# A fused decoder step: four small tasks of the heads moved to slots where others already stand

## The chip, the cores and the metric

The kernel runs on one core of a Trainium2 chip. Its engines are TensorE (PE in the rows, with its weight loads as PEld), VectorE (DVE), ScalarE (ACT), GpSimd (POOL) and SyncE (SP), which issues most of the transfers. The metric is the time of one execution on the device, in microseconds (us). Lower is better.

## The reference

One layer of a decoder is computed for 512 prompt tokens and 8 sample tokens (520 columns in all), in float32. The parts that matter here are the eight heads of two groups: differential attention, and a gated linear recurrence with a 128x128 state per head.

```python
z = rms_norm(x, norm_mix) @ w_in              # 2048 x 7168: q, k, v of attention; q, f, i, g of the recurrence
q, k = rotary(rms_norm(q)), rotary(rms_norm(k))
p = softmax(q k^T * scale, causal)            # two maps of 64 dimensions per head
o_att = (p[0] - lam * p[1]) @ v
# recurrence, per chunk: b = cumsum(log f)
a = tril((q exp(b)) (k exp(-b))^T)            # inner products within a chunk
o_rnn = a @ v + (q exp(b)) @ S
S = exp(b_last) * S + (k exp(b_last - b))^T @ v   # scaled keys times values
x = x + concat(norm(o_att), norm(o_rnn) * silu(g)) @ w_out
# then a convolutional feed-forward part and a per-layer input embedding
```

## The kernel before

Activations lie transposed: 128 features on the partitions, 520 tokens in the columns. Every large product takes a 128x1024 block of weights (a chunk) from memory. ScalarE rounds it into `w_hi` (line 1101), VectorE subtracts to get the rest, `w_lo` (`low`, line 1488), and TensorE runs five matmuls for each of the chunk's eight 128x128 tiles (lines 926 to 930): `w_hi` with the high and the low part of the activations, `w_lo` with the high part. Chunk buffers are two, so ScalarE's rounding of a chunk waits until TensorE is done with the chunk two before it.

The heads run in steps. In one step TensorE makes the 14 chunks of `w_in` for head h (q, k, v, f, i, r, g), and between them the small tasks of head h's attention and of head h-1's recurrence. The first step (head 0) has attention alone, seven steps have both (the loop over h from 1 to 7), and the last step has recurrence alone, beside chunks of `w_out`.

The step is cut into 28 slots (`HALVES`). A slot of TensorE is half a chunk, four tiles, and after it come the small tasks that the tables `ATTENTION` and `RECURRENCE` put there. Each of the engines walks through the same slots in the same order: in each even slot ScalarE makes `w_hi` and VectorE `w_lo` of the next chunk, then each does its own part of the slot's small tasks (function `small` of each engine). So a table entry orders the work on TensorE, ScalarE and VectorE at once, and an engine that waits for something in a slot holds back what stands behind it on that engine.

The small tasks write to two scratch tiles in PSUM, `scratch0` and `scratch1`, in turn: the first name in the table's order takes `scratch0`, the second `scratch1`, and so on (`Scratch.place`). Before a task, TensorE waits until the task before last, which had the same tile, has been read (semaphore `free`; function `task` of the tensor block). Names to follow:

- `ssq_q`, `ssq_k`, `ssq_r` (line 727): sums of squares for a norm. ScalarE takes Ln of the sum (which frees the scratch tile), then Exp, into `rr`, with a table load before each of the two. VectorE multiplies by it (`sq_sum<-z_q`, line 1525), and rotates.
- `kh_nat` (line 719, in: `r_kh`): the scaled keys are turned, four transposes, and ScalarE copies them.
- `upd` (line 829): products of turned keys and values. VectorE makes the states of the four blocks of it (lines 1625 and 1628), which frees the tile.
- `intra` (line 824): 40 inner products of 32x32. VectorE clips and masks them.
- `score0` to `score3` (line 769), `w0` to `w3` (line 719, in: `wgt`): scores of four blocks of queries, then their weights turned. ScalarE copies the turned weights. VectorE's last step for block i (`late_score`, line 1582, out: `wgt`) stands one slot after `score` i.

Of the kernel before, what the change touches and what calls it, by code (L numbers as in the profile page):

```python
# [96 lines left out]
    6: ["ssq_q"], 10: ["ssq_k"],  # L97
# [3 lines left out]
}  # L101
RECURRENCE = {
    0: ["att_out"], 1: ["ssq_a"], 3: ["i_nat"], 7: ["kh_nat"], 9: ["upd"], 11: ["intra"], 14: ["rnn"], 16: ["s_upd"], 18: ["s_rnn"], 19: ["s_rnn_turn"], 20: ["ssq_r"],
}
HALVES = 2 * HEAD_CHUNKS
ROTATE_AT = {8: "rot_q", 12: "rot_k"}
# [1923 lines left out]
```

## Time and profile before

| | |
|---|---|
| median of 3 runs | 2841.12 us (2840.48 to 2841.3) |
| the profiled execution | 2838.44 us |
| its span, first to last instruction | 2836.7 us |
| TensorE busy | 2799.5 us, 99% of the span |
| VectorE busy | 1516.2 us, 53% |
| ScalarE busy | 1034.1 us, 36% |

The span starts with some 30 us in which the inputs arrive and are turned; the heads run to about 980 us, and `w_out`, the feed-forward part and the embedding fill the rest. A row of a timeline gives the start in us from the span's start, the length in us, engine, line, operation, what it writes and reads, how often, and in brackets how long the engine was idle before it and what ended that. Matmuls overlap, so the length of one is more than the distance to the next. A step of the loop takes 105.3 us, and the seven of them look alike. The fourth head, from 353 to 458 us, is shown.

### The profile page before, as it was taken

How to read it: one execution, taken by the hardware profiler on the slowest of the kernel's cores; microseconds unless marked ns; L12 is line 12 of the kernel's file. 1: busy time of each engine (PE TensorE's matmuls, PEld its weight loads, DVE VectorE, ACT ScalarE, POOL GpSimd, SP SyncE). 2: the span in 40 equal slices, each digit the busy share in tenths (PEclk: the TensorE clock that was granted, in tenths of full speed). 3: DMA queues.
4: the chain of work that ended last, by engine and by line, in shares of the span. 5: the costliest groups of instructions: out<-in, count | busy, mean ns of one | idle time of the engine just before them, and what ended most of it. 6: DMA issues, size and time to landing. Idle time of an engine off the chain costs nothing.

```text
span 2836.7 us, 53314 instructions
## 1 busy us (share of the span) xinstructions
PE 2799.5 (99%) x20395; PEld 2580.4 (91%) x20395; DVE 1516.2 (53%) x2547; ACT 1034.1 (36%) x1450; POOL 20.0 (1%) x19
## 2 busy tenths in 40 slices
PE   6999999999999999999999999999999999999998
PEld 5898889889889998999999999999999999999998
DVE  5565565565566455445544545544455444465444
ACT  4455455455456233222332223322223222244322
POOL 2000000000000000000000000000000000000000
PEclk9999999999999999999999999999999999999999
DMA  5343343343345332332333332333323333233332
GB/s 195 104 122 112 103 120 109 102 124 105 106 126 188 114 91 82 91 93 80 92 103 90 89 90 86 94 95 89 93 82 94 95 93 92 84 92 90 108 108 84
DMA packets 547904, 291.37 MB, mean 103 GB/s; under 512 B 15848, under 2 KB 538914, under 8 KB 547786
## 3 DMA queue, kind: packets, MB, share of 16 engines
q1 hardware_dynamic: 516762, 268.49, 32.6%
q10 hardware_dynamic: 31040, 21.46, 2.4%
q8 instruction: 72, 1.18, 0.2%
q14 instruction: 30, 0.25, 0.0%
HBM read 268.44 MB, written 21.63 MB: 102 GB/s over the span
## 4 chain that ended last, share of the span: by engine, by line
PE 93%; DVE 3%; ACT 2%; issue 1%; SPq 1%; DMA 0%; ACTq 0%; DVEq 0%
PE product L926 28%; PE product L930 14%; PE product L928 14%; PE product L927 14%; PE product L929 14%; PE scratch L719 2%; PE scratch L727 1%; DVE w_lo L1488 1%; ACT w_hi L1101 1%; ACT score L1112 1%; PE scratch L808 1%; DVE act L1747 1%; PE scratch L769 1%; DVE s_state L1641 1%; PE scratch L824 0%
## 5 line engine op out<-in xcount | busy, mean ns | idle before, releaser
L926 PE MATMUL product<-act,w_hi 128*128 128x512 f32 x2816 | 1144.2, 406 | 10.4 <-DVE act L1747 9.6
L1488 DVE TENSOR_TENSOR w_lo<-w_raw,w_hi 128x1024 fp32r<-128x1024 f32 (+1 forms) x496 | 594.7, 1199 | 536.2 <-ACT w_hi L1101 536.0
L1101 ACT ACTIVATE w_hi<-w_raw 128x1024 fp32r<-128x1024 f32 (+1 forms) x496 | 514.6, 1038 | 1002.3 <-PE product L930 950.1
L930 PE MATMUL product<-act,w_lo 128*128 128x264 f32 x2816 | 805.9, 286 | 0.0
L928 PE MATMUL product<-act,w_hi 128*128 128x264 f32 x2816 | 801.5, 285 | 0.0
L927 PE MATMUL product<-act,w_hi 128*128 128x264 f32 x2816 | 800.1, 284 | 0.0
L929 PE MATMUL product<-act,w_lo 128*128 128x256 f32 x2816 | 792.6, 281 | 0.0
L928 PEld LDWEIGHTS product<-act,w_hi 128*128 128x128 f32 x2816 | 530.6, 188 | 127.6
L926 PEld LDWEIGHTS product<-act,w_hi 128*128 128x128 f32 x2816 | 533.4, 189 | 34.3 <-issue 24.0
L927 PEld LDWEIGHTS product<-act,w_hi 128*128 128x128 f32 x2816 | 533.4, 189 | 1.0
L930 PEld LDWEIGHTS product<-act,w_lo 128*128 128x128 f32 x2816 | 532.5, 189 | 0.0
L929 PEld LDWEIGHTS product<-act,w_lo 128*128 128x128 f32 x2816 | 530.2, 188 | 0.0
L926 PE MATMUL product<-u,w_hi 128*128 128x512 f32 x704 | 278.8, 396 | 0.0
L1501 DVE TENSOR_TENSOR low_part<-product,R 128x256 f32<-128x256 f32 x160 | 67.6, 422 | 319.8 <-PE product L930 312.4
L928 PE MATMUL product<-u,w_hi 128*128 128x264 f32 x704 | 200.0, 284 | 0.0
L927 PE MATMUL product<-u,w_hi 128*128 128x264 f32 x704 | 199.6, 284 | 0.0
L930 PE MATMUL product<-u,w_lo 128*128 128x264 f32 x704 | 199.1, 283 | 0.0
L929 PE MATMUL product<-u,w_lo 128*128 128x256 f32 x704 | 196.9, 280 | 0.0
L928 PEld LDWEIGHTS product<-u,w_hi 128*128 128x128 f32 x704 | 132.1, 188 | 31.8
L1509 DVE TENSOR_TENSOR xT<-product,xT 128x520 f32 (+1 forms) x96 | 67.1, 699 | 149.0 <-PE product L930 149.0
L930 PEld LDWEIGHTS product<-u,w_lo 128*128 128x128 f32 x704 | 132.7, 188 | 0.0
L926 PEld LDWEIGHTS product<-u,w_hi 128*128 128x128 f32 x704 | 132.2, 188 | 0.4 <-DVE w_lo L1488 0.3
(250 smaller groups left out, 2256.7 us busy)
## 6 DMA issues: line engine op xcount, KB each, us to landing
w_raw<-in_w_in SPq DMA_DIRECT2D x112, 512.0 KB, 3.9
w_raw<-in_w_gate SPq DMA_DIRECT2D x88, 512.0 KB, 3.8
w_raw<-in_w_up SPq DMA_DIRECT2D x88, 512.0 KB, 3.8
w_raw<-in_w_down SPq DMA_DIRECT2D x64, 384.0 KB, 3.3
w_raw<-in_w_down SPq DMA_DIRECT2D x64, 320.0 KB, 3.1
w_raw<-in_w_out SPq DMA_DIRECT2D x32, 512.0 KB, 4.1
w_raw<-in_w_ple_gate SPq DMA_DIRECT2D x32, 384.0 KB, 3.3
k_pages<-in_cache_k SPq DMA_DIRECT2D x128, 64.0 KB, 2.5
```

The lines of the kernel that those rows point to most:

```text
L719: return pe.transpose(out, in_, ident[0:n, 0:n])
L727: mm = pe.matmul(M[b][:, half, 0:TH], lhsT, rhs[:, half * TH:(half + 1) * TH], start=True, stop=True)
L769: mm = pe.matmul(M[b][:, m_, 0:w], q_rot[rows, i * P:(i + 1) * P], k_rot[rows, 0:w], start=True, stop=True)
L926: pe.matmul(both, hi, x[:, k, :, 0:TA], start=begin, stop=False)
L927: pe.matmul(far, hi, x[:, k, 1, TA:T], start=begin, stop=False)
L928: pe.matmul(far, hi, x[:, k, 0, TA:T], start=False, stop=False)
L929: pe.matmul(near, lo, x[:, k, 1, 0:TA], start=False, stop=end)
L930: mm = pe.matmul(far, lo, x[:, k, 1, TA:T], start=False, stop=end)
L1101: act.activation(w_hi[:, slot, 0:n, :], w_raw[:, slot, 0:n, :], ACT.Copy).then_inc(w_hi_ready, 1)
L1488: dve.tensor_tensor(flat(w_lo[:, slot, 0:n, :]), flat(w_raw[:, slot, 0:n, :]), flat(w_hi[:, slot, 0:n, :]).bitcast(F32), ALU.subtract).the ...
L1501: dve.tensor_tensor(low_part[:, :], low_sums(G[g]), R[:, 0:TA], ALU.mult).then_inc(g_low[g], 1)
L1509: dve.tensor_tensor(x, high_sums(G[g]), x, ALU.add).then_inc(g_low[g], 1)
```

## The change

Four entries of the two tables move. `kh_nat` goes from slot 7 to 6, ahead of `ssq_q`. `upd` goes from slot 9 to 10 and `intra` from 11 to 10, both ahead of `ssq_k`. `w2` goes from slot 22 to 21, ahead of `score3`.

```diff
-    21: ["score3"], 22: ["w2"], 24: ["w3", "s_out"], 25: ["s_turn"],
+    21: ["w2", "score3"], 24: ["w3", "s_out"], 25: ["s_turn"],
...
-    0: ["att_out"], 1: ["ssq_a"], 3: ["i_nat"], 7: ["kh_nat"], 9: ["upd"], 11: ["intra"], 14: ["rnn"], 16: ["s_upd"], 18: ["s_rnn"], 19: ["s_rnn_turn"], 20: ["ssq_r"],
+    0: ["att_out"], 1: ["ssq_a"], 3: ["i_nat"], 6: ["kh_nat"], 10: ["upd", "intra"], 14: ["rnn"], 16: ["s_upd"], 18: ["s_rnn"], 19: ["s_rnn_turn"], 20: ["ssq_r"],
```

Since the scratch tiles go by position in the list, some tasks also change their tile. In the loop, the list with the tile number is

```
before: ... i_nat 0, ssq_q 1, kh_nat 0, upd 1, ssq_k 0, intra 1, pages0 0 ... ssq_r 1, score3 0, w2 1, w3 0
after:  ... i_nat 0, kh_nat 1, ssq_q 0, upd 1, intra 0, ssq_k 1, pages0 0 ... ssq_r 1, w2 0, score3 1, w3 0
```

ScalarE, slots 6 and 7 of a step of the loop (`rr` is the norm of the queries, `mix_a_done` a flag set long before):

```order
 L1101 ACTIVATE w_hi<-w_raw 128x1024 [waits w_used,w_landed0]
+L1112 ACTIVATE kh_nat<-scratch1 128x512 [waits scratch1_full]
 L1112 ACT_TABLE_LOAD [waits mix_a_done]
-L1112 ACTIVATE rr<-scratch1,const 128x520 [waits scratch1_full]
-L1112 ACT_TABLE_LOAD
-L1112 ACTIVATE rr<-rr 128x520 [waits scratch1_free]
-L1112 ACTIVATE kh_nat<-scratch0 128x512 [waits scratch0_full]
+L1112 ACTIVATE rr<-scratch0,const 128x520 [waits scratch0_full]
+L1112 ACT_TABLE_LOAD
+L1112 ACTIVATE rr<-rr 128x520 [waits scratch0_free]
```

The copy of the turned keys goes from behind the two table loads and the two functions to the place ahead of them.

TensorE, the end of slot 10 of a step of the loop and the tasks behind it (before, `ssq_k` alone stood there, on `scratch0`):

```order
+L929 MATMUL product0<-act2,w_lo 128x256
+L930 MATMUL product0<-act2,w_lo 128x264
+L829 MATMUL scratch1<-i_nat,kh_nat 128x128 [waits i_nat_done,scratch1_free]
+L829 MATMUL scratch1<-i_nat,kh_nat 128x128 x3
+L824 MATMUL scratch0<-r_qm,r_km 32x32 [waits r_qm_done,exp_km,scratch0_free]
+L824 MATMUL scratch0<-r_qm,r_km 32x32 x39
+L727 MATMUL scratch1<-sqx,tables 128x260 [waits sq_k,scratch1_free]
 L727 MATMUL scratch1<-sqx,tables 128x260
```

The products of keys and values, the inner products and the sum of squares of the keys now follow each other. The first and the third write `scratch1`, and the third waits for `scratch1_free`.

VectorE, the same place (`s_iexp` belongs to `upd`; `sq_sum` and `z_k` to `ssq_k`):

```order
 L1544 COPY q_pad<-z_q 64x8
+L1488 TENSOR_TENSOR w_lo<-w_raw,w_hi 128x1024 [waits w_hi_ready]
 L1625 COPY state<-scratch1 128x128 [waits exp_b,scratch1_full]
 L1628 SCALAR_TENSOR_TENSOR state<-state,r_e,scratch1 128x128 [waits state_done] x3
 L1636 TENSOR_TENSOR s_iexp<-i_nat,tables 64x512 [waits scratch0_free]
-L1488 TENSOR_TENSOR w_lo<-w_raw,w_hi 128x1024 [waits w_hi_ready]
+L1616 TENSOR_SCALAR intra<-scratch0 128x512 [waits scratch0_full]
+L1618 TENSOR_TENSOR intra<-intra,tables 128x512 [waits scratch0_free]
 L1525 SCALAR_TENSOR_TENSOR sq_sum<-z_k,vecs,rr 128x520 [waits rr_k]
 L1527 TENSOR_TENSOR z_k<-sq_sum,tables 128x520 [waits zn_done]
-L1616 TENSOR_SCALAR intra<-scratch1 128x512 [waits scratch1_full]
-L1618 TENSOR_TENSOR intra<-intra,tables 128x512 [waits scratch1_free]
```

The `w_lo` of a chunk goes ahead of the states, and the two operations of `intra` ahead of those of the keys' norm.

TensorE, slot 21 of the same step (the last small task before this place is `ssq_r` on `scratch1`, behind slot 20):

```order
 L929 MATMUL product1<-act2,w_lo 128x256
 L930 MATMUL product1<-act2,w_lo 128x264
-L769 MATMUL scratch0<-z_k,z_q 128x512 [waits k_rot_done,q_rot_done,scratch0_free]
-L769 MATMUL scratch0<-z_k,z_q 128x512
+L719 MATMUL scratch0<-const,wgt 128x128 [waits wgt_done,scratch0_free]
+L719 MATMUL scratch0<-const,wgt 128x128 x2
+L769 MATMUL scratch1<-z_k,z_q 128x512 [waits k_rot_done,q_rot_done,scratch1_free]
+L769 MATMUL scratch1<-z_k,z_q 128x512
 L926 MATMUL product1<-act2,w_hi 128x512 [waits w_lo_ready]
 L927 MATMUL product1<-act2,w_hi 128x264
```

`score3` goes behind `w2`, from `scratch0` to `scratch1`.

## Rows read from the trace of the kernel before

**Rows 1.** The profile's page, part 1: engine, busy us, share, instructions.

```profile
PE 2799.5 (99%) x20395; PEld 2580.4 (91%) x20395; DVE 1516.2 (53%) x2547; ACT 1034.1 (36%) x1450; POOL 20.0 (1%) x19
```

**Rows 2.** All waits of TensorE from 100 to 960 us (total, times, longest).

```profile
PE scratch L854 <- DVE s_ro L1647: 0.2, 1, 0.2
```

**Rows 3.** Timeline of TensorE, fourth head, slots 6 to 11 (start, length, engine).

```profile
377.82 1.04 PE L727 MATMUL scratch<-sqx,tables 128*128 128x260 f32 x4
...
381.56 0.60 PE L719 MATMUL scratch<-const,r_kh 128*128 128x128 f32 x4
...
387.75 1.05 PE L829 MATMUL scratch<-i_nat,kh_nat 128*128 128x128 f32 x8
388.56 0.47 PE L926 MATMUL product<-act,w_hi 128*128 128x512 f32 x1
...
391.38 0.29 PE L930 MATMUL product<-act,w_lo 128*128 128x264 f32 x1
391.51 1.04 PE L727 MATMUL scratch<-sqx,tables 128*128 128x260 f32 x4
...
395.34 1.20 PE L824 MATMUL scratch<-r_qm,r_km 128*32 128x32 f32 x80
396.47 0.50 PE L926 MATMUL product<-act,w_hi 128*128 128x512 f32 x1
```

**Rows 4.** Timeline of ScalarE, same head, slots 6 and 7.

```profile
377.50 1.28 ACT L1112 ACT_TABLE_LOAD   x1
378.89 0.69 ACT L1112 ACTIVATE rr<-scratch,const 128x520 f32<-128x520 f32 x1
...
382.20 0.60 ACT L1112 ACTIVATE kh_nat<-scratch 128x512 f32<-128x512 f32 x1 [0.66 <-PE scratch L719]
```

**Rows 5.** Timeline of VectorE, same head, slots 6 to 10.

```profile
381.57 0.76 DVE L1525 SCALAR_TENSOR_TENSOR sq_sum<-z_q,vecs,rr 128x520 f32<-128x520 f32 x1 [2.23 <-ACT rr L1112]
...
384.46 1.22 DVE L1488 TENSOR_TENSOR w_lo<-w_raw,w_hi 128x1024 fp32r<-128x1024 f32 x1
...
389.66 0.29 DVE L1625 COPY state<-scratch 128x128 f32<-128x128 f32 x1
389.99 1.11 DVE L1628 SCALAR_TENSOR_TENSOR state<-state,r_e,scratch 128x128 f32<-128x128 f32 x3
```

**Rows 6.** Timelines of TensorE and VectorE in the last step, slot 9.

```profile
913.34 1.05 PE L829 MATMUL scratch<-i_nat,kh_nat 128*128 128x128 f32 x8
...
914.43 0.29 DVE L1625 COPY state<-scratch 128x128 f32<-128x128 f32 x1 [3.23 <-PE scratch L829]
```

**Rows 7.** Timeline of TensorE, fourth head, slots 21 to 24.

```profile
437.35 0.28 PE L930 MATMUL product<-act,w_lo 128*128 128x264 f32 x1
437.56 1.13 PE L769 MATMUL scratch<-z_k,z_q 64*128 64x512 f32 x4
...
441.60 0.49 PE L719 MATMUL scratch<-const,wgt 128*128 128x128 f32 x3
...
444.80 0.40 PE L926 MATMUL product<-act,w_hi 128*128 128x512 f32 x1
```

**Rows 8.** Timeline of ScalarE, fourth head, slot 20: Ln of `ssq_r`.

```profile
437.99 0.69 ACT L1112 ACTIVATE rr<-scratch,const 128x520 f32<-128x520 f32 x1
```

**Rows 9.** Timeline of VectorE, fourth head, slots 20 to 22.

```profile
436.71 0.62 DVE L1582 SCALAR_TENSOR_TENSOR wgt<-score,row_inv 128x384 f32<-128x384 f32 x1 [0.69 <-ACT score L1112]
...
443.03 1.23 DVE L1488 TENSOR_TENSOR w_lo<-w_raw,w_hi 128x1024 fp32r<-128x1024 f32 x1 [2.77 <-ACT w_hi L1101]
```

**Rows 10.** Timelines of TensorE and VectorE, first head, slot 21.

```profile
121.88 0.28 PE L930 MATMUL product<-act,w_lo 128*128 128x264 f32 x1
...
122.13 0.62 DVE L1582 SCALAR_TENSOR_TENSOR wgt<-score,row_inv 128x384 f32<-128x384 f32 x1 [0.68 <-ACT score L1112]
```

**Rows 11.** ScalarE and TensorE, first head, slot 6: a wait between them.

```profile
69.21 0.64 ACT L1112 ACTIVATE sqx<-z_q 128x520 f32<-128x520 f32 x1 [3.04 <-DVE z_q L1505]
...
69.99 1.11 PE L727 MATMUL scratch<-sqx,tables 128*128 128x260 f32 x4 [0.97 <-ACT sqx L1112]
```

## The prediction

> **What bounds the kernel now.** I read the page's busy times first: TensorE is busy for 99% of the span [rows 1]. The second view is the waits of TensorE over the heads, from 100 to 960 us. The whole answer is one wait of 0.2 us [rows 2]. So in the stage where tasks move, TensorE runs without a pause, and the kernel's time is the sum of what TensorE does. A move can then shorten the time only by making TensorE's own work cheaper, and it lengthens it by every wait that it makes on TensorE. The third view is the timelines of the three engines in one step of the loop, here the fourth head. Seven steps are alike, so a wait in one is paid seven times.
>
> **What the move takes off TensorE.** Nothing is removed: the same transposes, products and sums are issued. In front of the 32x32 inner products and in front of a score there is a longer gap, 0.21 us from the last large matmul at 437.35 to the score at 437.56 [rows 7]; these are matmuls on a part of the array. Of the moved tasks `intra` and `score3` are of that kind, and both still have whole-array work on either side. I take 0 for this part. The most it could be, if all four moved tasks saved one such gap, is 4 x 0.21 x 7 = 5.9 us. The other end is 0 too: none of the moved tasks gets a border that it did not have, so nothing there should cost more.
>
> **Slot 6: the scaled keys' turn.** TensorE loses nothing here: `kh_nat` starts where `ssq_q` did, at 377.82, and what it needs (`exp_left`) is made many slots earlier. ScalarE does lose. Before, it had its table loaded (377.50, 1.28 us) while TensorE was still at the slot's products, and Ln began at 378.89 [rows 4]. Now the copy of the turned keys stands ahead of that load. The copy starts 0.64 us after the transposes (381.56 to 382.20 today [rows 3, 4]), so at 378.46, and takes 0.60. The load runs from 379.06 to 380.34, and Ln is late by 1.45. The norm of the queries on VectorE moves from 381.57 [rows 5] to 383.02. VectorE is nearly without a gap from there to its work on the states (389.66), so this lateness is carried on.
>
> **Slot 10: three tasks, two tiles.** `upd` and `ssq_k` both write `scratch1`, with only `intra` between them, so `ssq_k` has to wait until VectorE has read `upd`. Before, 2.95 us of products lay between `upd` and `ssq_k`, and they had different tiles.
>
> - When TensorE would be ready: `upd` takes 0.81 us (387.75 to 388.56) and leaves slot 9, so slot 10 ends at 391.51 - 0.81 = 390.70. There `upd` runs to 391.51, `intra` takes 1.13 (395.34 to 396.47) plus 0.09 for the longer gap ahead of it, and `ssq_k` could start at 392.73 [rows 3].
> - When VectorE is done with `upd`: from the queries' norm to the states it is 8.09 us today (381.57 to 389.66 [rows 5]). The next chunk's `w_lo` (1.22) now goes ahead of the states. 383.02 + 8.09 + 1.22 = 392.33. The copy and the three updates take 1.44 (389.66 to 389.99, and 1.11), so 393.77.
> - From the end of the work of another engine to TensorE's start I take 0.14 us: ScalarE's squares end at 69.85, and the waiting sum starts at 69.99 [rows 11].
>
> The wait is 393.77 + 0.14 - 392.73 = 1.2 us, seven times 8.3 us. The bounds: if VectorE had caught up and only followed TensorE, the states would start 1.09 us after `upd`, as in the last step where VectorE is idle before them [rows 6]. That is at 391.79, they would end at 393.23, and the wait would be 0.64 us, in all 4.5. If ScalarE's chain slips by another half microsecond, the wait is 1.7 us, in all 11.9. I take 1.2, as VectorE's sequence can be read row by row. Later in the step VectorE and ScalarE have gaps, so nothing else of slot 10 is late, by my reading.
>
> **Slot 21: the third weights' turn before the last score.** Two new waits stand here.
>
> - `w2` needs `wgt` of block 2, which VectorE ends at 437.33 [rows 9]. TensorE comes to `w2` at about 437.47, 0.12 after the last large matmul [rows 7], a little less than a whole-array task shows (391.38 to 391.51 [rows 3]). It is a tie, up to 0.1 us late.
> - `score3` goes to `scratch1`, which `ssq_r` has written. It is free when ScalarE has taken Ln, at 437.99 + 0.69 = 438.68 [rows 8]. With 0.14 TensorE may start at 438.82. It would be ready at 437.56 + 0.30 = 437.86, the 0.30 for three transposes (their row says 0.49 with overlap [rows 7]; eight half products of this width take 0.81 [rows 3]). The wait is 0.96 us, and it swallows the tie of `w2`. Seven times, 6.7 us.
>
> Before, `score3` went to `scratch0`, long free, and `w2` came one slot later, when Ln was done too. The bounds per step are 0.8 (the signal at once, the transposes at 0.49) and 1.1. As `score3` comes 0.3 + 0.96 = 1.26 us later, the exponentials and the rounding of the next chunk come up to 1.26 later as well, and its `w_lo` ends at up to 444.26 + 1.26 = 445.52 [rows 9]. TensorE needs it at 444.80 + 0.96 = 445.76 [rows 7]. It is covered with 0.24 us; without that cover each 0.1 us costs 0.7 in all.
>
> **The first step** has no `ssq_r`, but there TensorE is earlier against VectorE: `w2` could start at 122.00, and `wgt` ends at 122.75 [rows 10]. With 0.14 it is a wait of 0.9 us, once. In the last step VectorE has room, and `ssq_k` is absent: 0.
>
> **The sum.** 8.3 + 6.7 + 0.9 = 15.9 us. The profiled execution took 2838.44 us, 1.74 more than its span, and the median of the runs lies 2.68 above it. So the profile of the changed kernel should have 2854.3, and the median 2841.12 + 15.9 = 2857.0 us.
>
> **A rule to weigh.** By the waits of TensorE alone [rows 2], two tiles are enough for these tasks, and the sum would be 0. The Trainium skill (Perfetto Trace Analysis, Optimization Strategy) says that the same bubble coming again and again on the engine that should be saturated can mean that PSUM has no room for the next tile. By that rule the two tiles are what runs out where three tasks meet, and the time is the sum above. No run so far shows it, since the tasks stood apart.
>
> **Rivals.**
>
> 1. VectorE catches up, so slot 10 costs only 0.64 us: 4.5 + 6.7 + 0.9 = 12.1, or 2853.2 us. For it: ScalarE may have its table loaded ahead of the copy. Against it: the order has the copy first.
> 2. The weights come late too: VectorE's late `w_lo` of slot 8 (384.46 [rows 5]) would end at 387.13, and TensorE wants it at 387.75 [rows 3]. If ScalarE or the transfers slip by another 0.8 us, TensorE waits at slot 10 and at slot 24, some 0.7 us per step more: 15.9 + 4.9 = 20.8, or 2861.9 us. Against it: 0.6 us of cover.
> 3. It is faster: breaks between large products cost a gap each, and four of them go. From a saving of 5.9 us with no waits the time is 2835.2 us. It decides if VectorE frees `scratch1` before 392.6 and ScalarE before 437.7. The rows say over a microsecond later for the one and one for the other.
> 4. The waits are real and cost nothing, because something else on TensorE was waiting at those places: 2841 us. Against it: there are no waits that could go [rows 2].
> 5. Each of ScalarE's table loads that now stands behind a copy has a pause behind it. Ln starts 0.11 us after the load at 377.50 ends [rows 4], so the trace is against it. With one pause of 1.4 us as an estimate the wait in slot 10 would be 2.6 us, and the time 2866.8 us. The Trainium skill (ScalarE: Activation LUTs, What ACT_TABLE_LOAD costs) gives 1.28 us for the load, as the row has, and a drain of 1.38 us more, which the row does not show.
>
> **How the numbers follow.** Forecast 0.64, rival 1 0.16, rival 2 0.08, rival 3 0.04, rival 4 0.05, rival 5 0.03. The range goes from 2850 (rival 1 with the lower bound in slot 21, 5.6, and 2 us of the gaps saved: 4.5 + 5.6 + 0.9 - 2 = 9.0) to 2862 (rival 2), and leaves out rivals 3 to 5. 0.2% is 5.7 us, about what a measurement of this kernel can tell from no change. Slower by more than that are the forecast and rivals 1, 2 and 5: 0.91. Faster is rival 3: 0.04. Within it is rival 4: 0.05.
>
> **What would show it.** The waits of TensorE over the heads should have two new rows: the sum of squares (line 727) waiting for the states (line 1628), seven times about 1.2 us, and the score (line 769) waiting for ScalarE's Ln (line 1112), seven times about 1 us. The turn of `wgt` should wait once, in the first step. On ScalarE the copy of the turned keys should be followed by a table load, and Ln of `ssq_q` should start 1.4 to 1.5 us later against TensorE. If the wait of the sums is near 0.6, rival 1 holds. If the first large matmul of a slot waits for `w_lo`, rival 2 does. With no such waits, the forecast is wrong at its root.

## The result and the profile after

The changed kernel takes 2855.14 us (median of 5 runs, 2854.43 to 2856.04), against 2841.12 us before (median of 5 runs): 14.0 us more, ratio 1.0052 with a 95% interval of 1.0039 to 1.0064, which is 11 to 18 us. Forecast were 2857.0 us. Its profiled execution took 2855.54 us, its span is 2853.8 us.

First the waits of TensorE over the heads, 100 to 980 us of the changed kernel (total, times, longest). It answers to [rows 2].

```profile
PE scratch L727 <- DVE state L1628: 6.9, 7, 1.0
PE scratch L769 <- ACT rr L1112: 5.2, 7, 0.7
PE scratch L854 <- DVE s_ro L1647: 0.8, 5, 0.2
PE scratch L719 <- DVE wgt L1582: 0.7, 1, 0.7
PE product L926 <- DVE w_lo L1488: 0.7, 2, 0.5
```

The first, second and fourth row are the three waits of the forecast, in their numbers: seven, seven and one. The third was there before as well, in all but one step a little under what the view lists. The last belongs to the last step, and a second trace of the same kernel does not have it (below).

Slots 6 and 10 of the fourth head on TensorE, answering to [rows 3]:

```profile
384.28 0.60 PE L719 MATMUL scratch<-const,r_kh 128*128 128x128 f32 x4
...
396.94 0.29 PE L930 MATMUL product<-act,w_lo 128*128 128x264 f32 x1
397.07 1.05 PE L829 MATMUL scratch<-i_nat,kh_nat 128*128 128x128 f32 x8
398.05 1.20 PE L824 MATMUL scratch<-r_qm,r_km 128*32 128x32 f32 x80
400.23 1.15 PE L727 MATMUL scratch<-sqx,tables 128*128 128x260 f32 x4 [0.98 <-DVE state L1628]
```

ScalarE before it, slots 6 and 7, answering to [rows 4]:

```profile
382.88 1.06 ACT L1101 ACTIVATE w_hi<-w_raw 128x1024 fp32r<-128x1024 f32 x1 [2.85 <-DMA w_raw<-in_w_in]
384.92 0.60 ACT L1112 ACTIVATE kh_nat<-scratch 128x512 f32<-128x512 f32 x1 [0.97 <-PE scratch L719]
385.53 1.28 ACT L1112 ACT_TABLE_LOAD   x1
386.82 0.69 ACT L1112 ACTIVATE rr<-scratch,const 128x520 f32<-128x520 f32 x1
```

And VectorE, answering to [rows 5]:

```profile
389.50 0.76 DVE L1525 SCALAR_TENSOR_TENSOR sq_sum<-z_q,vecs,rr 128x520 f32<-128x520 f32 x1 [3.70 <-ACT rr L1112]
...
397.60 1.23 DVE L1488 TENSOR_TENSOR w_lo<-w_raw,w_hi 128x1024 fp32r<-128x1024 f32 x1
398.74 0.28 DVE L1625 COPY state<-scratch 128x128 f32<-128x128 f32 x1
399.06 1.12 DVE L1628 SCALAR_TENSOR_TENSOR state<-state,r_e,scratch 128x128 f32<-128x128 f32 x3
```

Read them as one chain. ScalarE stands idle for 0.97 us until the transposes are done, copies, and only then loads its table. From the start of slot 6's small tasks, Ln now takes 2.54 us to start (384.28 to 386.82), where it took 1.07 (377.82 to 378.89). VectorE is idle for 3.70 us before the queries' norm, where it was idle for 2.23. From there to the states it has no gap. They end at 400.18, and the sum of squares starts at 400.23.

Slot 21 of the same head on TensorE, then the Ln that it waits for on ScalarE, answering to [rows 7, 8]:

```profile
444.86 0.28 PE L930 MATMUL product<-act,w_lo 128*128 128x264 f32 x1
444.99 0.52 PE L719 MATMUL scratch<-const,wgt 128*128 128x128 f32 x3
446.25 1.13 PE L769 MATMUL scratch<-z_k,z_q 64*128 64x512 f32 x4 [0.74 <-ACT rr L1112]
```

```profile
444.21 1.28 ACT L1112 ACT_TABLE_LOAD   x1
445.50 0.69 ACT L1112 ACTIVATE rr<-scratch,const 128x520 f32<-128x520 f32 x1
```

Ln ends at 446.19, the score starts at 446.25. The turn of the weights does not wait in the loop. It does in the first step, answering to [rows 10]:

```profile
124.46 0.52 PE L719 MATMUL scratch<-const,wgt 128*128 128x128 f32 x3 [0.74 <-DVE wgt L1582]
```

The length of a step can be read from a small matmul that each step ends with (line 863). Before and after:

```profile
455.57 0.30 PE L863 MATMUL scratch<-const 128*32 128x64 f32 x2
560.86 0.30 PE L863 MATMUL scratch<-const 128*32 128x64 f32 x2
```

```profile
464.01 0.30 PE L863 MATMUL scratch<-const 128*32 128x64 f32 x2
571.27 0.30 PE L863 MATMUL scratch<-const 128*32 128x64 f32 x2
```

A step grew from 105.29 to 107.26 us, by 1.97; in seven steps 13.8 us. The first step adds 0.9, so 14.7 of the change's time is in these places. The spans of the two traces differ by 17.1 us. Of the rest, 1.0 is the late `w_lo` in the last step, which only one of two traces has, and 1.6 lies before 110 us, where nothing has moved: TensorE's granted clock from 40 to 75 us is a mean of 0.90 in the trace before and 0.85 in the trace after. In the other traces of this study it is between 0.80 and 0.90 there, whatever the kernel. So a step's length is a better measure than a single span.

### The profile page after: what moved, and what is told of

Same layout as the page of the kernel before. It is cut to its first block, busy times and chain, and to the rows that moved or that the text cites. A ratio compares the mean times of both kernels' runs of the same rounds, so it can differ in the third digit from the quotient of the medians.

```text
span 2853.8 us, 53314 instructions
## 1 busy us (share of the span) xinstructions
PE 2804.0 (98%) x20395; PEld 2581.8 (90%) x20395; DVE 1517.1 (53%) x2547; ACT 1035.4 (36%) x1450; POOL 20.1 (1%) x19
## 4 chain that ended last, share of the span: by engine, by line
PE 85%; DVE 7%; ACT 4%; issue 2%; SPq 1%; DMA 1%; ACTq 0%; DVEq 0%
PE product L926 26%; PE product L930 13%; PE product L928 13%; PE product L927 13%; PE product L929 13%; PE scratch L719 2%; DVE w_lo L1488 2%; ACT L1112 1%; ACT w_hi L1101 1%; ACT score L1112 1%; PE scratch L727 1%; DVE sqx L1534 1%; PE scratch L808 1%; DVE act L1747 1%; DVE s_state L1641 1%
```

## The experiments

They were timed in two series, each beside the kernel before: the first four in the first (2840.51 us), the last three in the second (2840.55 us). The price of a task or a group of tasks is read in one way throughout: from the start of the last large matmul ahead of it to the start of the second one behind it, less the 0.36 us that this distance has with nothing in between.

**One part at a time.** The third weights' turn alone:

```diff
-    21: ["score3"], 22: ["w2"],
+    21: ["w2", "score3"],
```

> The kernel before with one part of the change: the third weights' turn goes from slot 22 to slot 21, ahead of score3. Theory: TensorE waits for ScalarE's Ln of ssq_r in seven steps (0.74 us each in the view of waits, 0.87 longer for the slot) and once for the weights in the first step (0.94), so 7.0 us slower than before. Rival (a break between large products costs a gap, and one break goes): 0 to 1.5 us faster, no wait of line 769 on ScalarE. Rival (the wait is made up by slack elsewhere): the wait is in the view, the time is that of before.

It took 2848.16 us, 7.6 us more than before (ratio 1.0026, 1.0016 to 1.0036). Its waits in the heads:

```profile
PE scratch L769 <- ACT rr L1112: 5.2, 7, 0.7
PE scratch L719 <- DVE wgt L1582: 0.7, 1, 0.7
...
```

The remaining row, for `s_ro`, is that of the kernel before. The two waits of slot 21 are there and the ones of slot 10 are not. A step is 106.23 us, 0.94 more than before. The pair costs 2.44 us, 0.87 more than the two tasks apart (1.25 and 0.32), and the last weights' turn with what follows it in slot 24 costs 0.05 to 0.09 more than before.

The scaled keys' turn alone:

```diff
-    3: ["i_nat"], 7: ["kh_nat"], 9: ["upd"],
+    3: ["i_nat"], 6: ["kh_nat"], 9: ["upd"],
```

> The kernel before with one part of the change: the scaled keys' turn goes from slot 7 to slot 6, ahead of ssq_q; upd and intra stay in slots 9 and 11. Theory: ScalarE's Ln of ssq_q comes 1.5 us later and VectorE's states too, but upd and ssq_k are a slot apart and on different tiles, so TensorE does not wait: within 1 us of before. Rival (the late ScalarE costs time by itself, through late w_lo of the next chunk): 3 us or more slower, with waits of the large product on VectorE's w_lo.

2839.2 us against 2840.51, ratio 0.9997 (0.9988 to 1.0007), and a step of 105.29 us as before. No new wait. But ScalarE and VectorE are late as forecast; the timeline of VectorE in this kernel:

```profile
384.25 0.76 DVE L1525 SCALAR_TENSOR_TENSOR sq_sum<-z_q,vecs,rr 128x520 f32<-128x520 f32 x1 [3.53 <-ACT rr L1112]
...
392.35 0.29 DVE L1625 COPY state<-scratch 128x128 f32<-128x128 f32 x1
```

Against TensorE the norm is 1.47 us late, as in the changed kernel (5.22 us behind the start of slot 6's small tasks, 379.03 to 384.25; before it was 3.75, 377.82 to 381.57). That costs nothing as long as nobody stands behind the states. It also shows that a group of two saves nothing: the turn and the sum behind it took 0.43 and 0.87 us apart and take 1.31 together.

The products and inner products alone:

```diff
-    7: ["kh_nat"], 9: ["upd"], 11: ["intra"], 14: ["rnn"],
+    7: ["kh_nat"], 10: ["upd", "intra"], 14: ["rnn"],
```

> The kernel before with one part of the change: upd and inner products go to slot 10, ahead of ssq_k; the scaled keys' turn stays in slot 7, behind ssq_q. Theory: ssq_k waits for VectorE's states in each of the seven steps, but VectorE is early by 1.5 us, so the wait is only what the two tiles impose, 0.5 to 0.64 us, 3.5 to 4.5 us slower than before. Rival (the keys' turn has no part in it): the wait is 1.0 us as in the changed kernel, 7.5 us slower. Rival (no wait without the keys' turn): time of before.

2843.88 us, 3.4 us more (ratio 1.0013, 1.0004 to 1.0022). A step is 105.79 us, 0.50 more. Its wait, and VectorE at the states:

```profile
PE scratch L727 <- DVE state L1628: 2.8, 7, 0.4
...
```

```profile
390.65 1.22 DVE L1488 TENSOR_TENSOR w_lo<-w_raw,w_hi 128x1024 fp32r<-128x1024 f32 x1
392.69 0.29 DVE L1625 COPY state<-scratch 128x128 f32<-128x128 f32 x1 [0.82 <-PE scratch L829]
```

Here VectorE is early, idle for 0.82 us, and follows TensorE. What is left is the price of the shared tile by itself.

**Only the order in slot 6 undone.** The changed kernel, with slot 6 turned round on every engine:

```diff
-        plan.append((RECURRENCE.get(s, []) if recurrence else []) + (ATTENTION.get(s, []) if attention else []))
+        r, a = (RECURRENCE.get(s, []) if recurrence else []), (ATTENTION.get(s, []) if attention else [])
+        plan.append(a + r if s == 6 else r + a)
```

> The changed kernel with one order turned round: in slot 6 ssq_q comes first and the scaled keys' turn behind it, on all engines. Theory: Ln of ssq_q is as early as in the kernel before, and the wait of ssq_k falls from 1.0 to 0.5 or 0.6 us: 3 to 4 us faster than the changed kernel, 10 to 11 us slower than before. Rival (the order on ScalarE has no part in it, only the shared tile): time of the changed kernel, 14 us slower than before.

2852.11 us: 11.6 us more than before (ratio 1.0042, 1.0028 to 1.0055), where 10 to 11 were expected, and 2.5 to 3.0 less than the changed kernel (2854.61 and 2855.14 us, both timed in other series), where 3 to 4 were expected. A step is 106.70 us, 0.57 less than in the changed kernel, 4.0 in seven. Its waits (lines are one higher here):

```profile
PE scratch L770 <- ACT rr L1113: 5.2, 7, 0.7
PE scratch L728 <- DVE state L1629: 2.8, 7, 0.4
...
```

The wait for the states falls from 6.9 to 2.8 us, that of slot 21 stays. So 2.5 to 4 us of the loss come from the order in slot 6, and with `upd` and `ssq_k` a slot apart the same order cost nothing. The order has two parts: on TensorE the sum comes 0.43 us later, behind the turn, and on ScalarE the copy stands ahead of the table load. No run has the one without the other. But VectorE's 0.82 us of idle time above would cover the 0.43 alone, so by the rows it takes the copy ahead of the load to make the wait longer.

**The groups in another order.** The groups stay in their slots, in another order inside them: slot 6 `ssq_q, kh_nat`; slot 10 `ssq_k, upd, intra`; slot 21 `score3, w2`.

```diff
+        plan.append(a + r if s in (6, 10) else r + a)
-    21: ["w2", "score3"],
+    21: ["score3", "w2"],
```

> The changed kernel with the same groups in the same slots, in another order inside them, so that no task follows the reader of its tile: slot 6 ssq_q, kh_nat; slot 10 ssq_k, upd, intra; slot 21 score3, w2. Theory (a group saves TensorE nothing, and all of the change's loss is waits): 0 to 2.5 us slower than before, 12 to 14 faster than the changed kernel, and no wait of more than 0.2 us on TensorE in the heads. Rival (breaks cost a gap each, and the waits only hid the gain): 3 to 6 us faster than before. Rival (some loss comes from grouping by itself, such as late w_lo): more than 4 us slower than before.

2843.53 us, 3.0 us more than before (ratio 1.0009, 1.0000 to 1.0018), 0.5 above the expected range, and 11.1 less than the changed kernel in the same series, where 12 to 14 were expected. The rival with a hidden gain falls. Slot 10 on TensorE:

```profile
392.47 1.04 PE L728 MATMUL scratch<-sqx,tables 128*128 128x260 f32 x4
393.35 1.05 PE L830 MATMUL scratch<-i_nat,kh_nat 128*128 128x128 f32 x8
394.33 1.20 PE L825 MATMUL scratch<-r_qm,r_km 128*32 128x32 f32 x80
395.46 0.50 PE L927 MATMUL product<-act,w_hi 128*128 128x512 f32 x1
```

With no wait in it the group costs 3.08 us between large products; the three tasks apart cost 0.87, 0.88 and 1.32, which is 3.07. A step is still 0.38 us longer, 0.08 of it in slot 21 and 0.30 in slot 24. Slot 21 is not free of the shared tile: with only `score3` between them, `w2` has the tile that `ssq_r` has written, and starts 0.06 us after ScalarE's Ln ends (440.53). ScalarE there, and the load of the turn's weights on TensorE:

```profile
439.84 0.69 ACT L1113 ACTIVATE rr<-scratch,const 128x520 f32<-128x520 f32 x1
440.59 0.31 PEld L720 LDWEIGHTS scratch<-const,wgt 128*128 128x128 f32 x3 [0.89 <-ACT rr L1113]
```

In the first step, which has no `ssq_r`, the same pair costs 1.53 us against 1.56 apart; in the loop it costs 1.65. In slot 24 VectorE ends the last weights at 449.69, and their turn starts at 449.84 where it could have started at 449.57:

```profile
448.94 0.75 DVE L1583 SCALAR_TENSOR_TENSOR wgt<-score,row_inv 128x512 f32<-128x512 f32 x1 [0.79 <-ACT score L1113]
```

The copy of the third weights now stands ahead of the rounding of the next chunk on ScalarE, whose `w_lo` stands ahead of these weights on VectorE. That is my reading of the order; I did not run a kernel for it alone. So by the rows what is left of the loss is two more waits, both too short for the view to list.

**The wait that was there before.** In the kernel before, TensorE waits a little in slot 19 of every step of the loop for VectorE's clipped products (`s_ro`); the view lists one of the seven. Those products can be made a slot earlier:

```diff
+        plan.append(a + r if s == 17 else r + a)
-    16: ["s_upd"], 18: ["s_rnn"],
+    16: ["s_upd"], 17: ["s_rnn"],
```

> The kernel before with one move that the view of waits points to: the sample tokens' products with the state (s_rnn) go from slot 18 to the end of slot 17, so that VectorE has clipped them before TensorE comes to their turn in slot 19. Theory (a wait gone from TensorE is time gained, where nothing new waits): the wait of line 854 for s_ro goes, 0.3 us a step, 2.1 us faster than before. Rival (the wait turns into another one in slots 17 to 20): same time as before.

2836.52 us, 4.0 us less than before (ratio 0.9985, 0.9976 to 0.9994), and less than any other kernel here. A step is 104.74 us, 0.55 less; I had expected 0.3. Slots 17 to 19 on TensorE, first before, then here:

```profile
421.22 0.70 PE L769 MATMUL scratch<-z_k,z_q 64*128 64x256 f32 x4
...
424.92 0.62 PE L849 MATMUL scratch<-s_state,z_r 128*1 128x128 f32 x16
425.47 0.33 PE L719 MATMUL scratch<-const,wgt 128*128 128x128 f32 x1
...
428.38 0.28 PE L930 MATMUL product<-act,w_lo 128*128 128x264 f32 x1
428.80 0.61 PE L854 MATMUL scratch<-tables,s_ro 128*128 128x4 f32 x4
429.27 0.42 PE L719 MATMUL scratch<-const,s_p 128*128 128x128 f32 x2
```

```profile
421.16 0.70 PE L770 MATMUL scratch<-z_k,z_q 64*128 64x256 f32 x4
421.80 0.62 PE L850 MATMUL scratch<-s_state,z_r 128*1 128x128 f32 x16
...
428.18 0.29 PE L931 MATMUL product<-act,w_lo 128*128 128x264 f32 x1
428.30 0.50 PE L855 MATMUL scratch<-tables,s_ro 128*128 128x4 f32 x4
428.66 0.41 PE L720 MATMUL scratch<-const,s_p 128*128 128x128 f32 x2
```

The group of slot 19 starts 0.12 us after the last large matmul, where it started 0.42 after it, and costs 1.93 us in place of 2.34: 0.41 less, as the wait went. The other 0.14 comes from slots 17 and 18: the score with the products behind it takes 1.37 us and the first weights' turn alone 0.11, together 1.48; before, the score took 0.82 and the products with the turn 0.80, together 1.62.

**The changed kernel again**, unedited.

> The changed kernel once more, for a second trace beside the other kernels of this series. Theory: 14 to 15 us slower than before, the same waits in the steps of the loop (1.0 and 0.7 us), and no late w_lo in the last step, whose 1.0 us in the first trace was an accident. Rival: the late w_lo of the last step is there again, so it belongs to the change.

2854.61 us, 14.1 us more (ratio 1.0051, 1.0036 to 1.0065). The waits in the loop are the same, a step is 107.27 us, and the last step has no late `w_lo`:

```profile
PE scratch L727 <- DVE state L1628: 6.9, 7, 1.0
PE scratch L769 <- ACT rr L1112: 5.2, 7, 0.7
PE scratch L719 <- DVE wgt L1582: 0.7, 1, 0.7
PE scratch L854 <- DVE s_ro L1647: 0.5, 3, 0.2
```

## Why the prediction was right

- *TensorE is the bound, and a wait on it is time.* Shown. The growth of the steps gives the growth of the time: seven times 1.97 and 0.9 are 14.7, measured 14.0 and 14.1; seven times 0.94 and 0.9 are 7.5, measured 7.6; seven times 0.50 is 3.5, measured 3.4. In all kernels the two agree within 1.3 us. What was wrong is that TensorE runs without a pause in the heads: it waited 0.3 us in slot 19 of each of the seven steps, too little for the view to list but once, and moving `s_rnn` gained 4.0 us there and beside it. That wait is in both kernels, so it does not touch the sum.
- *The groups save nothing.* Shown for these tasks where no wait stands: 1.31 for 1.30 in slot 6, 3.08 for 3.07 in slot 10, 1.53 for 1.56 in slot 21 of the first step. The 5.9 us of the third rival were not there.
- *Slot 6 makes ScalarE late by 1.45.* Ln is 1.47 later against TensorE (1.07 to 2.54), and VectorE's idle time before the norm grew by 1.47 too (2.23 to 3.70). By itself it costs 0, with slot 10 it costs 2.5 to 4.
- *Slot 10, 1.2 us a step.* Measured 1.07 between the large products (4.14 against 3.07 for the tasks apart), 0.98 in the view of waits. Without the turn in slot 6 it is 0.50, near the lower bound (0.64, or 0.55 with the 0.05 us from VectorE's end to TensorE's start that the loop shows).
- *Slot 21, 0.96 a step.* Measured 0.87, and 0.08 more in slot 24, which the sum has at nothing: the prediction weighed the late `w_lo` there and not the last weights behind it.
- *The first step, 0.9.* Measured 0.94.
- *The sum, 15.9 us.* Measured 14.0. The term that was most too large is the 0.14 us from an engine's end to TensorE's start. It came from a single row. In the two waits of the loop it is 0.05 and 0.06 (in the one of the first step 0.15), and 14 waits times 0.085 are 1.2 us of the 1.9. The rest is well within the interval. So is rival 1's 12.1: the time alone, 1.9 us from either, does not tell the forecast from rival 1. The rows do: VectorE has no gap before the states, and the wait is 0.98 us and not near 0.6.
- *The rule on bubbles.* The Trainium skill (Perfetto Trace Analysis, Optimization Strategy) says that a gap that repeats on the engine that should be saturated can mean too little room in PSUM for the next tile. The trace agrees: 0.98 and 0.74 us in each of seven steps, both on a tile whose reader is not done. That a third tile would take the waits off is not shown, as no run has one; another order took off 11.1 us with the same two.
- *The fifth rival.* Its pause behind a table load is not there: Ln starts 0.01 us after the load at 385.53 ends.

## What to carry to other kernels

Where tasks take turns on two buffers, a place in a list is also a choice of buffer: look up who had the tile before, and when its reader is done, before putting tasks next to each other. A list of waits has a floor: seven waits of 0.3 us showed up as one of 0.2. Bringing the tasks together saves only what the trace shows as a gap between them, and here whole-array tasks showed none. An engine that is off the bound can be late at no cost until someone waits behind it, so the price of a move depends on the other moves made with it: the turn of the keys and the move to slot 10 cost 0 and 3.4 us apart, and 6.4 to 7 together (the changed kernel less the one with the weights' turn alone).

## What was not expected of the hardware

Two tasks on parts of the array, next to each other, cost less than apart. A score (64 rows) and the products with one output row took 1.37 us together; apart they take 0.82, and 0.73 in the last step. In the kernel before, the state's products and the sample scores of slot 16 take 2.25 us together, and 1.25 and 1.19 where each stands alone in the last and the first step. That is 0.18 and 0.19 us. Where one of the neighbours used the whole array, the saving was 0.04 us at most (0.80 against 0.73 and 0.11 for the products with the turn in slot 18, 3.08 against 3.07 in slot 10). The runs show the sizes, not the mechanism.
